# Squared-ReLU MLP in a two-layer decoder trunk: the second matmul as seven block products in three of four quarters

### What does this kernel compute?

```
def squared_relu_mlp(h, w1, w2):      # w1: 1024 x 4096, w2: 4096 x 1024
    a = jax.nn.relu(h @ w1)
    return (a * a) @ w2

def reference(x, ...):
    h = x
    for i in range(DEPTH):            # DEPTH = 2
        if i % 2 == 0:
            h = h + conv_mixers(rms_norm(h, ev_norm_g[j]), ...)
        else:
            h = h + chunked_spatial_gating(rms_norm(h, od_norm_g[j]), ...)
        h = h + squared_relu_mlp(rms_norm(h, mlp_norm_g[i]), mlp_w1[i], mlp_w2[i])
    return rms_norm(h, final_norm_g)
```

### What does the change do?

In macro tiles 1 to 3 and quarters 0 to 2, the second matmul is done by `block_second`: the same Winograd form, with `hid` cut by even and odd token tiles and by halves of the hidden columns, and `w2` cut into four blocks of 512 x 512. Its seven products are each made for all four tile pairs `q` before the next product begins, and each product's bank is added to `h` where it stands: 28 additions for a quarter, 24 on VectorE and 4 as a copy on ScalarE and an addition on GpSimd. Four sums of `hid` for each `m` are made on VectorE (`hsum`). The four sums of `w2` are made once, in macro tile 0 (`form`), and stored in `wblk`; a quarter then reads seven blocks of 512 KB where it read two pieces of 1 MB. Quarter 3 and macro tile 0 keep the plain form. `hid` and `w2` are float16 instead of bfloat16. The sums of `xnT` also pair even and odd token tiles now. The ring is cut into pages of 1 KB, 46 KB in the MLPs (56 KB for mixer 1), in place of 56 KB in slots of 8 KB. The cached form of `w1_1` is stored in macro tile 0, not in 1.

```diff
-LOW = 4
-NSLOT = 7
+LOW = 32
+WTOP = 46
+WMIX = 56
...
+    wblk = nc.dram_tensor("wblk", [6, 7, 128, 2048], H16, kind="Internal").ap()
...
+        W2ORDER = ("b11", "b21", "t3", "t2", "t1", "t4", "b22")
+        W2PLACE = {"b11": 0, "b21": 1, "t3": 2, "b22": 3, "t1": 4, "t2": 5, "t4": 6}
...
-                        pieces.append((f"w2_{L}", fq * 1024, d * 512))
-        assert len(pieces) == n_mt * NPIECE
+                        pieces.append((_mt, f"w1_{L}", fq, m))
+                    if _mt > 0 and fq < 3:
+                        for nm in W2ORDER:
+                            pieces.append((_mt, f"w2_{L}", fq, nm))
+                    else:
+                        for d in range(2):
+                            pieces.append((_mt, f"w2_{L}", fq * 1024, d * 512))
+        cnum = {}
...
         def fresh(i):
-            return i // NPIECE <= first_mt(i)
+            return pieces[i][0] == 0
+
+        def split2(i):
+            return pieces[i][1][:2] == "w2" and not summed(i) and pieces[i][2] < 3072
 
         def store_back(i):
-            return i // NPIECE == first_mt(i) and i + NPIECE < len(pieces)
+            return fresh(i) and n_mt > 1
 
         def size(i):
-            return 2048 if plain(i) else 3584 if blocks(i) else 4096
+            return 2048 if plain(i) or summed(i) else 3584 if blocks(i) else 4096
...
+            top = LOW if low_only[0] or wn.startswith("ev") or last else WMIX if in_mix1[0] and wn.startswith("od") else WTOP
...
+            tries = [(LOW, top), (0, LOW)] if blocks(i) else [(0, LOW), (LOW, top)]
+            for lo, hi in tries + [(0, top)]:
+                a_ = fit(lo, min(hi, top))
+                if a_ is not None:
+                    live[i] = (a_, n)
+                    return a_
+            return None
...
         def xsum(c):
+            ev, od = (slice((2 * c + r) * 128, (2 * c + r + 1) * 128) for r in range(2))
             cs = slice(c * 128, (c + 1) * 128)
-            ct = slice(512 + c * 128, 512 + (c + 1) * 128)
-            a11, a12, a21, a22 = xnT[:, 0:4, ct], xnT[:, 4:8, ct], xnT[:, 0:4, cs], xnT[:, 4:8, cs]
+            a11, a12, a21, a22 = xnT[:, 0:4, od], xnT[:, 4:8, od], xnT[:, 0:4, ev], xnT[:, 4:8, ev]
...
+
+        def relu_sq_half(src, rkeys, t_, s_, k, m):
+            small("act", lambda e: e.activation(out=t_.v, in_=src, func=AF.Relu), rkeys, t_.k())
+            tt("pool", hid.v[:, 2 * k:2 * k + 2, m, s_ * 256:(s_ + 1) * 256].rearrange("p r (q t) -> p q r t", q=2),
+               t_.v.rearrange("p (q r t) -> p q r t", q=2, r=2), t_.v.rearrange("p (q r t) -> p q r t", q=2, r=2), ALU.mult,
+               t_.k(), hk(2 * k, m, s_ * 256, s_ * 256 + 256) + hk(2 * k + 1, m, s_ * 256, s_ * 256 + 256))
...
+            def plain_second(fq, prev, post, flush):
...
+                form = split2(p2[0]) and store_back(p2[0])
+                if form:
+                    w_a, w_b = (where[i].v.rearrange("p a b -> p (a b)") for i in p2)
+                    ka, kb = (where[i] for i in p2)
+                    lo, hi = slice(0, 2048), slice(2048, 4096)
+                    ts = [Hs.v[:, j, :, :].rearrange("p a b -> p (a b)") for j in range(3)]
...
+                    dst = wblk[L * 3 + fq].rearrange("b p n -> p b n")
+                    wkey = lambda *bs: [("wk", f"w2_{L}", fq, b_) for b_ in bs]
+                for tb in range(NTB):
+                    for d in range(2):
+                        if (tb, d) in bk:
+                            b = bk[tb, d]
+                            part(p2[d], tb, b, rest, False, True)
+                        else:
+                            b = get_bank()
+                            part(p2[d], tb, b, range(8), True, True)
+                        add_to_h(b, tb, d)
+                        put_bank(b)
+                    if form and tb == 1:
+                        P.op("act", lambda e: e.dma_start(out=dst[:, 0:2, :], in_=where[p2[0]].v.rearrange(
+                            "p (b a) n -> p b (a n)", b=2)), reads=ka.k(), writes=wkey(0, 1), dma=f"wq{fq % 2}")
+                        tt("dve", ts[0], w_b[:, lo], w_a[:, lo], ALU.subtract, kb.k(0, 2048) + ka.k(0, 2048), tk[0])
+                    if form and tb == 3:
+                        tt("dve", ts[1], w_b[:, hi], ts[0], ALU.subtract, kb.k(2048, 4096) + tk[0], tk[1])
+                    if form and tb == 5:
+                        tt("dve", ts[2], w_a[:, hi], ts[1], ALU.subtract, ka.k(2048, 4096) + tk[1], tk[2])
+                        P.op("act", lambda e: e.dma_start(out=dst[:, 4:7, :], in_=Hs.v.rearrange("p j a n -> p j (a n)")),
+                             reads=Hs.k(), writes=wkey(4, 5, 6), dma=f"wr{fq % 2}")
+                    post(tb)
+                    if fq < 3 and tb >= 2:
+                        prep_to(min((fq + 1) * 6 + tb - 1, (fq + 1) * 6 + 4))
+                if form:
+                    tt("dve", w_b[:, lo], w_b[:, hi], w_b[:, lo], ALU.subtract, kb.k(), kb.k(0, 2048))
+                    P.op("act", lambda e: e.dma_start(out=dst[:, 2:4, :], in_=where[p2[1]].v.rearrange(
+                        "p (b a) n -> p b (a n)", b=2)), reads=kb.k(), writes=wkey(2, 3), dma=f"ws{fq % 2}")
+                flush()
+                for i in p2:
+                    release(i)
+
+            HOP = {"a11": (0, 1), "a12": (1, 1), "a22": (1, 0), "s2": (0, 0)}
+            HSUM = {"s1": 0, "s3": 1, "s4": 2}
+            W2OF = {nm: b_ for nm, (a_, b_) in PROD.items()}
...
+            def hsum(m):
+                (a11, k11), (a12, k12), (a22, k22), (a21, k21) = (
+                    (f(m), k(m)) for f, k in (hsrc(nm) for nm in ("a11", "a12", "a22", "s2")))
+                (s1, k1), (s3, k3), (s4, k4) = ((f(m), k(m)) for f, k in (hsrc(nm) for nm in ("s1", "s3", "s4")))
+                tt("dve", s3, a11, a21, ALU.subtract, k11 + k21, k3)
+                tt("dve", s1, a21, a22, ALU.add, k21 + k22, k1)
+                tt("dve", a21, s1, a11, ALU.subtract, k1 + k11, k21)
+                tt("dve", s4, a12, a21, ALU.subtract, k12 + k21, k4)
+
+            def block_second(fq, prev, post):
+                wi = {}
+                bank = {}
+                OUT = {"m1": (("c", 1, 0),), "m7": (("r", 0, 1),), "m6": (("c", 0, 0),), "m2": (("p", 1, 0),),
+                       "m5": (("c", 0, 1),), "m4": (("r", 0, 0),), "m3": (("c", 1, 1),)}
+
+                def mm(nm, q, ks=(0, 1, 2, 3), done=True):
+                    if nm not in wi:
+                        wi[nm] = take((f"w2_{L}", fq, W2OF[nm]))[0]
+                    (which, row, d), = OUT[nm]
+                    new = nm in ("m1", "m7", "m2") and ks[0] == 0
+                    if new:
+                        bank[which, q] = get_bank()
+                    b = bank[which, q]
+                    w_ = where[wi[nm]]
+                    f, k_ = hsrc(PROD[nm][0])
+
+                    def go(e):
+                        for x_, m in enumerate(ks):
+                            ins = e.matmul(banks[b][:], lhsT=f(m)[:, q * 128:(q + 1) * 128], rhs=w_.v[:, m, :],
+                                           start=new and x_ == 0, stop=done and x_ == len(ks) - 1, skip_group_check=True)
+                        return ins
+                    P.op("pe", go, reads=[k for m in ks for k in w_.ki(m) + k_(m)], writes=[("ps", b)])
+                    if not done:
+                        return
+                    tb = 2 * q + row
+                    if nm == "m2":
+                        t_ = rb()
+                        small("act", lambda e: e.activation(out=t_.v, in_=banks[b][:], func=AF.Copy), [("ps", b)], t_.k())
+                        tt("pool", h[:, tb, d * 512:(d + 1) * 512], t_.v, h[:, tb, d * 512:(d + 1) * 512], ALU.add,
+                           t_.k() + [("h", tb, d)], [("h", tb, d)])
+                    else:
+                        add_to_h(b, tb, d)
+                    if nm in ("m2", "m4", "m3"):
+                        put_bank(b)
+
+                prev.C()
+                mm("m1", 0, (0, 1, 2), False)
+                prev.D4()
+                hsum(2)
+                mm("m1", 1, (0, 1, 2), False)
+                prev.D3()
+                mm("m1", 2, (0, 1, 2), False)
+                mm("m1", 3, (0, 1, 2), False)
+                for q in range(4):
+                    mm("m1", q, (3,))
+                release(wi["m1"])
+                post(0)
+                mm("m2", 0, (0, 1, 2), False)
+                mm("m2", 1, (0, 1, 2), False)
+                hsum(3)
+                mm("m2", 0, (3,))
+                mm("m2", 1, (3,))
+                for x_, nm in enumerate(("m2", "m7", "m6", "m5", "m4", "m3")):
+                    for q in range(2 if nm == "m2" else 0, 4):
+                        mm(nm, q)
+                    release(wi[nm])
+                    post(1 + x_)
+                post(7)
+
...
                     plain_part()
+                blocky = pieces[base][0] > 0 and fq < 3
...
                     job.B7()
```

(102 more changed lines are left out.)

90 lines of the change are left out of this document (40 added, 50 removed).

### Where does the old version spend its time?

One profiled execution on the slowest core, in us unless ns is written; L12 is line 12 of the kernel. 1 busy time (PEld: TensorE's weight loads), 2 busy tenths in 40 slices (PEclk: granted clock), 3 DMA queues, 4 the chain that ended last, 5 costly groups with the idle time before them and its releaser, 6 DMA issues.

```text
span 2602.6 us, 40516 instructions; the slowest of 8 cores (2594.9 to 2603.0 us)
## 1 busy us (share of the span) xinstructions
PE 2537.1 (97%) x12817; PEld 1216.9 (47%) x12952; DVE 1379.5 (53%) x2261; ACT 1069.6 (41%) x1808; POOL 816.2 (31%) x1021
## 2 busy tenths in 40 slices
PE   5999999999999999999999999999999999999998
PEld 2544444444454444444454444454445444445443
DVE  4754546644575335664457533574355743367334
ACT  2442255345344236425434333643533433364223
POOL 5044343344203233334410333133430033314323
PEclk9999999999999999999999999999999999999999
DMA  9989885666662232176554233124446333312322
GB/s 187 219 187 210 212 143 151 134 139 148 232 198 90 90 128 84 41 219 166 182 203 162 90 127 133 41 84 150 152 146 203 110 121 122 122 47 90 120 89 81
DMA packets 122944, 361.33 MB, mean 139 GB/s; under 512 B 24432, under 2 KB 71536, under 8 KB 105712
## 3 DMA queue, kind: packets, MB, share of 16 engines
q1 hardware_dynamic: 73536, 230.67, 25.9%
q0 software_dynamic: 38112, 55.58, 14.2%
q10 hardware_dynamic: 11088, 72.49, 8.0%
HBM read 326.20 MB, written 88.08 MB: 159 GB/s over the span
## 4 chain that ended last, share of the span: by engine, by line
PE 88%; DMA 5%; DVE 4%; issue 2%; ACT 1%; SPq 0%; POOL 0%; ACTq 0%; DVEq 0%; POOLq 0%
PE bank L939 33%; PE bank L851 26%; PE bank L792 11%; PE bank L778 10%; PE bank L922 3%; DMA scr_s<-Z 2%; PE bank L613 2%; DVE Z L446 2%; PE bank L1062 1%; PE bank L723 1%; DMA Z<-ev_w_in 1%; DMA scr_a<-Z 1%; DMA Z<-scr_a 1%; DVE Z L1121 1%; DMA Z<-scr_s 1%
## 5 line engine op out<-in xcount | busy, mean ns | idle before, releaser
L939 PE MATMUL bank<-Z 128*128 128x512 bf16 x3993 | 897.9, 379 | 5.4
L446 POOL TENSOR_TENSOR Z<-Z 128x512 bf16<-128x512 f32 x512 | 530.5, 1050 | 737.7 <-ACT Z L836 386.4
L800 DVE TENSOR_TENSOR h<-bank,h 128x512 f32<-128x512 f32 x640 | 430.7, 688 | 468.3 <-PE bank L939 386.1
L939 PEld LDWEIGHTS bank<-Z 128*128 128x128 bf16 x4096 | 399.5, 98 | 475.4 <-issue 0.2
L446 DVE TENSOR_TENSOR Z<-bank,Z 128x512 f32<-128x512 f32 x336 | 232.1, 691 | 482.2 <-PE bank L851 461.4
L851 PE MATMUL bank<-Z 128*128 128x512 f16 x1792 | 430.4, 380 | 9.8 <-DVE Z L446 9.6
L858 ACT ACTIVATE Z<-bank 128x512 f32<-128x512 f32 x336 | 189.7, 589 | 529.7 <-PE bank L851 527.5
L778 PE MATMUL bank<-xnT,Z 128*128 128x512 f16 x1792 | 397.9, 381 | 3.0 <-DVE xnT L625 3.0
L836 ACT ACTIVATE Z<-Z 128x512 f32<-128x512 f32 x336 | 211.6, 630 | 331.6 <-DVE Z L446 331.4
L851 PE MATMUL bank<-xnT,Z 128*128 128x512 f16 x1344 | 327.0, 379 | 0.0
L851 PEld LDWEIGHTS bank<-Z 128*128 128x128 f16 x1792 | 174.6, 98 | 224.7 <-issue 16.8
(11 more groups left out here) (101 smaller groups left out, 1741.6 us busy)
## 6 DMA issues: line engine op xcount, KB each, us to landing
Z<-wcache SPq DMA_DIRECT2D x66, 1024.0 KB, 5.1
Z<-wcache SPq DMA_DIRECT2D x55, 896.0 KB, 4.5
wcache<-Z ACTq DMA_DIRECT2D x29, 1024.0 KB, 8.9
wcache<-Z SPq DMA_DIRECT2D x28, 896.0 KB, 8.1
Z<-w POOLq DMA_DIRECT2D x48, 512.0 KB, 6.3
Z<-wcache ACTq DMA_DIRECT2D x21, 1024.0 KB, 6.2
h<-x SPq DMA_DIRECT2D x32, 512.0 KB, 10.8
Z<-w POOLq DMA_DIRECT2D x16, 1024.0 KB, 14.5
```

What stands on the lines that cost most here:

```text
L446: P.op(eng, lambda e: e.tensor_tensor(out=out, in0=in0, in1=in1, op=op), reads=reads, writes=writes)
L800: small("dve", lambda e: e.tensor_tensor(out=h[:, tb, d * 512:(d + 1) * 512], in0=banks[b][:], in1=h[:, tb, d * 512:(d + 1) * 512], op=ALU ...
L939: r = e.matmul(banks[b][:], lhsT=lhs(kc, tb), rhs=where[slot].v[:, kc, :], start=start and x_ == 0, stop=stop and x_ == len(ks) - 1)
```

### How long did it take before?

| | us |
|---|---|
| time, median of 3 (2611.36 to 2613.62) | 2611.64 |
| time of the profiled execution | 2604.92 |
| span of its slowest core | 2603.0 |
| PE busy | 2537.1 (97%) |
| VectorE (DVE) busy | 1379.5 (53%) |
| ScalarE (ACT) busy | 1069.6 (41%) |
| GpSimd (POOL) busy | 816.2 (31%) |

### What happened to the run time?

The edit cost 3.5% of the run time.

| | before | changed |
|---|---|---|
| time, median, us | 2611.5 (10 runs) | 2705.2 (9 runs) |
| changed / before | | 1.0348, 95% interval 1.0332 to 1.0365 |
| spans of the cores, us | 2594.9 to 2603.0 | 2685.4 to 2703.0 |
| mean granted clock of TensorE | 0.995 to 0.997 | 0.980 to 0.983 |

What follows compares the result with a forecast made beforehand. The prediction took PE (TensorE) to bound the kernel where the change acts. From 2611.6 us it took off 62 us of matmuls and added 7 us for waits and macro tile 0: 2557 us, between 2547 and 2582 us.

Steps and rivals of the forecast that it cites:

- 288 matmuls of 0.216 us fewer, 62 us: Second matmuls of 18 quarters: 16 of 128 matmuls go in each, saving 62 us, all on the path.
- VectorE has 20 us of work beside 24.2 us of TensorE, so it keeps up: Block second matmul: VectorE keeps up with little slack; PE waits from lateness estimated at 0.3 us a quarter, 5 us.
- A sum costs 0.434 us: VectorE in block quarters: 16 sums of 0.434 us each a quarter, part of 12.4 us of added work.
- Macro tile 0 costs 2 us more: Macro tile 0: 24 long weight sums and about 20 MB of stores, mostly beside PE, allowed 2 us.
- The rest of the kernel stays as it is: Outside the block quarters and macro tile 0, the mixers included: the forecast sum has no term for any change.
- The way to the other side that was named: Block quarters: late weight blocks while VectorE's backlog holds banks; over 3.4 us each eats the saving, 4 us gives 2622; slower 0.04.

### Why was the prediction wrong?

**The main cause.** In each of the 18 quarters that use the block products TensorE stops once, at the end of the *first* matmul: 3.67 us pass between two matmul starts on average, where 0.216 us is the pace. Behind most of these gaps (102 of 144 over the eight cores) it then runs some six to eight matmuls at 0.43 instead of 0.216 us each. The gaps cost 62 us and the lower clock 22 us more than before the change, together 4.7 us a quarter, where removing 16 of 240 matmuls saves 3.46 us. What makes TensorE stop is a queue order: four new sums of the activations stand on VectorE ahead of one addition; behind that addition wait two ReLUs and a copy on ScalarE, and the next matmul adds into the bank being copied. The plain second matmuls that stood at this place, 3.5 us of work with the products among them, had hidden the copy. With these four sums merely placed behind the additions, nothing removed, the MLPs of macro tiles 1 to 3 took 1254.8 us instead of 1315.4, and the wait fell from 3.43 to 0.95 us. Moving the matmul back in TensorE's order instead, so that ten others fill the wait, gave 1279.8 us.

Point by point:

- *288 matmuls of 0.216 us fewer, 62 us.* Right as a count and as a price; the block products run at that pace, 106 of them in 22.9 us, with 4.3 us of waits in the whole span. With both edits together (the four sums later, the matmul later) the MLPs of macro tiles 1 to 3 still came only to 1250.2 us, 29 of the 62 us: three matmuls of a quarter still start 0.25 to 1.0 us late, which makes about 29 us.
- *VectorE has 20 us of work beside 24.2 us of TensorE, so it keeps up; where it or the chain over ScalarE and GpSimd is late, waits cost 0.3 us a quarter, 5 us in all.* This is the step that failed. Over the second matmul it held: the block products waited 4.3 us in the whole span. But half of the sums of `hid` were put into the first matmul, among additions that TensorE waits for over ScalarE, and there the order in the queue counts, not the load: VectorE was busy 62% of the span. The MLPs of macro tiles 1 to 3 rose by 36 us where 62 us less work was to show, so what was put at 5 us measured 98 us.
- *A sum costs 0.434 us.* Wrong where it counts. The row that it was read from holds weight sums which mostly ran while GpSimd was idle (149 of 168). In the block quarters GpSimd squares `hid` at the same time: the four sums in question took 3.1 to 3.3 us, not 1.7, and the 288 sums of `hid` 0.79 us on average. In the changed kernel a sum took 0.417 us alone and 1.26 us under a GpSimd instruction, while an addition that reads a PSUM bank took 0.691 us either way. The Trainium skill, page "SBUF — State Buffer", section "Who interferes with whom", says that a VectorE instruction with two SBUF inputs contends with a GpSimd instruction that reads SBUF, and that one with at most one SBUF input, outside the 2-port performance modes, does not; the trace agrees, with the numbers just given. The price alone did not decide: in their later place the four sums took longer still, 4.47 us, and held up nothing.
- *The clock.* Not priced at all. The mean granted clock fell from 0.996 to 0.98. From macro tile 1 on, 117 matmul starts stood 0.40 to 0.45 us apart, the 1.2 GHz pace, 25 us more than at 2.4 GHz; with the wait at 0.95 us there were 33, 7 us, and before the change 13, 3 us (one core each). The Trainium skill, page "TensorE: Matmul & The Clock Gate", section "HAM oscillation — how this bites in real kernels", describes a loop in which the clock falls at every wait, so that the cost of the low clock is paid in each turn instead of once. The trace agrees for 102 of the 144 gaps; here it is 22 of the 98 us lost.
- *Macro tile 0 costs 2 us more.* This term failed too: it cost 40 us in its two MLPs. Without the sums and block stores 37 of them were gone (437.0 instead of 473.9 us for the two). What was missed is that a quarter's last store is issued at its end and lands 10 to 14 us later, that the next weight load must wait for the same pages, and that GpSimd issues this load with the squares of `hid` queued behind it. With that store moved to the start of the quarter, same bytes, and the sum ahead of it left out, MLP 0 was back at 218.8 us, but MLP 1 only went from 234.7 to 229.9; what holds MLP 1 was not found.
- *The rest of the kernel stays as it is.* Two mixer stages lost 15 us. A kernel with plain second matmuls everywhere, but the new ring and pairing, still took 1.0071 times the time of before, 13 us of it in these mixers; what in it costs them that time stays open.
- *The way to the other side that was named*: late weight blocks and VectorE's backlog holding the banks, over 3.4 us a quarter. Its size was near the truth (4 us was tried, 5.4 us measured), but by luck, since its mechanism was not there: on the profiled core TensorE never waited for a weight block in the block products, and for a bank only 2.6 us in all.

The three terms account for the miss. The forecast was 55 us faster and the kernel became 91 us slower, 146 us apart: 93 us in the waits and the clock (98 instead of 5), 38 us in macro tile 0 (40 instead of 2) and 15 us in the mixers (instead of none).

With the two causes undone (the four sums later, the matmul later, no sums or block stores of `w2`) the kernel took 0.9952 (0.9920 to 0.9984) of the time before. So they are most of the outcome: without them 3.5% slower becomes 0.5% faster. They are not all of the miss, since the short waits and the mixers remain, and this kernel leaves out the sums of `w2` that a right result needs.

### What carries over to other kernels?

Where TensorE is 97% busy and every step runs through three queues in order, ask of each added instruction not whether its engine has time, but what stands behind it in the queue and whether TensorE waits for that; place it behind the last such instruction. Here that was worth 61 us without removing anything. Look for the places where the change removes filler: here 16 matmuls, 3.5 us, had hidden a copy for which TensorE now waits 0.95 us at best, and the new form put the two side by side. A store that reads a buffer about to be refilled belongs early in that buffer's last use, above all where the engine that issues the refill also computes (239.2 to 218.8 us in one MLP).

### What did the runs show of the hardware?

- VectorE sums of 128 x 512 float16 with both inputs in SBUF: median 0.417 us alone and 1.26 us under a GpSimd `tensor_tensor`. Two GpSimd squares took 2.28 to 2.35 us where they overlapped such sums, and 2.04 us otherwise.
- Gaps of 3.4 to 3.8 us between matmul starts were followed in 102 of 144 cases by 5 to 13 matmuls at 0.43 us start to start, and then 0.216 us again; the fall came within the first seven or eight matmuls after the gap. Behind the gap of 1.33 us at the same place, with the sums moved, all matmuls kept 0.216 us (core 5, 18 cases).
- A 1 MB store from the ScalarE queue took 9.8 to 13.8 us to land in macro tile 0, while that core's DMA engines were busy for 82% and 92% of the two MLPs (core 5).
